# 256-token down products: the weight split one chunk further ahead, and in front of the drain and square of the chunk in between

### Which function is being tuned?

```python
def swiglu(x, w_gate, w_up, w_down):
    return (jax.nn.silu(x @ w_gate) * (x @ w_up)) @ w_down

h = h + swiglu(rms_norm(h, norm_ffn[l]), w_gate[l], w_up[l], w_down[l])
...
return rms_norm(h, norm_final)
```

### What was edited?

In the four 256-token down products both ACT and DVE run a new order: split 1 first; then for each chunk c split c+2 and only then the drain (or squares) of c. In the last two iterations the splits are those of the next product's chunks 0 and 1 (the second only if that product has a norm in front of it; none after the last product). The special placing at the end of `w_dn` half 1 (`soon`) falls away for this product. All instructions stay the same in kind, size and number; no buffer is added.

```diff
+    def staged_two_ahead(eng, pr, split, evac):
+
+        split(pr.base + 1, pr.loaded(1), (pr.base + 1) % RING, pr.size)
+
+        def body(c, slot, k, r):
+            split(c + 2, pr.loaded(k + 2, r), (slot + 2) % RING, pr.size)
+            evac(c, slot, k + RING * r)
+
+        chunk_loop(eng, pr.base, pr.n - 2, body, unroll=leads(pr.squares) or context_ahead(pr, 0))
+        for i in (pr.n - 2, pr.n - 1):
+            c = pr.base + i
+            if pr.ahead is not None and (i == pr.n - 2 or pr.ahead.norm):
+                q = i - (pr.n - 2)
+                split(pr.end + q, pr.ahead.loaded(q), (pr.end + q) % RING, pr.ahead.size)
+            evac(c, c % RING, i)
+
+    def two_ahead(pr):
+        return pr.kind == "down" and pr.tokens == S
...
-        staged(act, pr, split, evac, chained[pr.base], hi=True)
+        if two_ahead(pr):
+            staged_two_ahead(act, pr, split, evac)
+        else:
+            staged(act, pr, split, evac, chained[pr.base], hi=True)
...
-        staged(dve, pr, split, evac, chained[pr.base], lambda a: stream_drain(dve, a))
+        if two_ahead(pr):
+            staged_two_ahead(dve, pr, split, evac)
+        else:
+            staged(dve, pr, split, evac, chained[pr.base], lambda a: stream_drain(dve, a))
```

### Where does the old version spend its time?

One profiled execution on the slowest core, in us unless ns is written; L12 is line 12 of the kernel. 1 busy time (PEld: TensorE's weight loads), 2 busy tenths in 40 slices (PEclk: granted clock), 3 DMA queues, 4 the chain that ended last, 5 costly groups with the idle time before them and its releaser, 6 DMA issues.

```text
span 2208.5 us, 41625 instructions
## 1 busy us (share of the span) xinstructions
PE 2122.0 (96%) x18110; PEld 1820.5 (82%) x18110; DVE 1131.6 (51%) x1717; ACT 808.7 (37%) x1187; POOL 58.6 (3%) x59
## 2 busy tenths in 40 slices
PE   7997899999999999989999999999999999999998
PEld 7886699997888888867778888888888888789998
DVE  5654775567333335766473333355333347756555
ACT  5331454444221234236442222243222234355433
POOL 0000030000000000120000000000000000200000
PEclk9999899999999999999999999999999999999999
DMA  7516654544323214437522232232232225354553
GB/s 284 200 62 237 224 176 165 194 154 151 148 80 126 95 66 137 94 111 277 188 97 91 89 114 95 78 141 79 88 110 95 83 98 153 108 200 152 173 174 111
DMA packets 56626, 303.54 MB, mean 137 GB/s; under 512 B 13728, under 2 KB 17184, under 8 KB 27552
## 3 DMA queue, kind: packets, MB, share of 16 engines
q1 hardware_dynamic: 56480, 301.40, 39.7%
HBM read 300.33 MB, written 1.05 MB: 136 GB/s over the span
## 4 chain that ended last, share of the span: by engine, by line
PE 83%; DVE 10%; ACT 4%; issue 2%; DMA 1%; ACTq 0%; SPq 0%; DVEq 0%
PE ps L467 23%; PE ps L469 22%; PE ps L468 22%; DVE w_lo L454 3%; PE ps L496 2%; DVE a_lo L1260 1%; PE ps L2167 1%; ACT w_hi L448 1%; PE ps L2156 1%; PE ps L2148 1%; PE ps L1920 1%; ACT a_hi L1167 1%; DVE nrm L1274 1%; DVE mx L2259 1%; PE ps L589 1%
## 5 line engine op out<-in xcount | busy, mean ns | idle before, releaser
L467 PE MATMUL ps<-a_hi,w_hi 128*128 128x512 f32 (+1 forms) x2088 | 718.1, 344 | 3.4 <-DVE w_lo L454 3.4
L469 PE MATMUL ps<-a_hi,w_lo 128*128 128x512 f32 (+1 forms) x2088 | 712.6, 341 | 0.0
L468 PE MATMUL ps<-a_lo,w_hi 128*128 128x512 f32 (+1 forms) x2088 | 712.6, 341 | 0.0
L454 DVE TENSOR_TENSOR w_lo<-raw,w_hi 128x2048 fp32r<-128x2048 f32 (+2 forms) x230 | 469.6, 2045 | 163.7 <-ACT w_hi L448 163.2
L448 ACT ACTIVATE w_hi<-raw 128x2048 fp32r<-128x2048 f32 (+2 forms) x229 | 391.4, 1716 | 184.0 <-PE ps L469 172.5
L467 PEld LDWEIGHTS ps<-a_hi,w_hi 128*128 128x128 f32 x2088 | 396.4, 190 | 53.2 <-issue 3.7
L468 PEld LDWEIGHTS ps<-a_lo,w_hi 128*128 128x128 f32 x2088 | 396.5, 190 | 44.5
L469 PEld LDWEIGHTS ps<-a_hi,w_lo 128*128 128x128 f32 x2088 | 396.4, 190 | 44.5
L467 PE MATMUL ps<-ff_hi,w_hi 128*128 128x512 f32 (+1 forms) x880 | 306.9, 349 | 4.4 <-DVE w_lo L454 4.4
L468 PE MATMUL ps<-ff_lo,w_hi 128*128 128x512 f32 (+1 forms) x880 | 305.0, 347 | 0.0
L469 PE MATMUL ps<-ff_hi,w_lo 128*128 128x512 f32 (+1 forms) x880 | 304.9, 346 | 0.0
(11 more groups left out here) (402 smaller groups left out, 1949.4 us busy)
## 6 DMA issues: line engine op xcount, KB each, us to landing
raw<-in_w_gu SPq DMA_DIRECT2D x110, 1024.0 KB, 4.8
raw<-in_w_ada SPq DMA_DIRECT2D x72, 1024.0 KB, 5.2
raw<-in_w_dn SPq DMA_DIRECT2D x80, 704.0 KB, 4.1
raw<-in_w_in SPq DMA_DIRECT2D x26, 1024.0 KB, 5.4
raw<-in_w_out SPq DMA_DIRECT2D x12, 1024.0 KB, 4.9
direct<-in_w_cmp SPq DMA_DIRECT2D x4, 1024.0 KB, 7.1
h<-in_x SPq DMA_DIRECT2D x2, 1024.0 KB, 6.9
nb<-in_rpb SPq DMA_DIRECT2D x32, 64.0 KB, 6.9
```

The costliest lines, as they stand in the source:

```text
L454: nc.vector.tensor_tensor(w_lo[slot][:, cols], raw[b][:, cols], w_hi[slot][:, cols].bitcast(F32), ALU.subtract).then_inc(lo_ready if done ...
L467: nc.tensor.matmul(banks[m], w1, a1, start=start and k == 0, stop=False)
L468: nc.tensor.matmul(banks[m], w1, a2, start=False, stop=False)
L469: last = nc.tensor.matmul(banks[m], w2, a1, start=False, stop=stop and k == pr.kt - 1)
```

### How long did it take before?

| | |
|---|---|
| median of 3 runs | 2210.34 us (2210.2 to 2220.16) |
| the profiled execution | 2209.76 us |
| its span | 2208.5 us |
| PE matmul busy | 2122.0 us, 96% |
| DVE busy | 1131.6 us, 51% |
| ACT busy | 808.7 us, 37% |
| POOL busy | 58.6 us, 3% |
| TensorE clock granted, mean | 0.983 of full |

### Did it help?

The kernel needs nearly the same time, 0.21% more.

| | before | after |
|---|---|---|
| median of 22 runs each, taken in turn | 2212.14 us (2207.12 to 2220.16) | 2216.56 us (2208.0 to 2223.76) |
| ratio, with its 95% interval | | 1.0021 [1.0012, 1.003] |
| the profiled execution | 2209.76 us | 2215.6 us |
| its span | 2208.5 us | 2214.3 us |
| granted clock, mean | 0.983 | 0.980 |

The account below looks back on a forecast made before the run. A 4.51 us loop of ACT and DVE, not PE, was taken to pace `w_dn` half 1. Terms: 0 + 0 + 2.9 + 2.5 - 2.1 = +3.3 us on 2209.76; median 2213.5, range 2208.0 to 2217.5.

Parts of the forecast that it names:

- Halves 0, worth 0: Both halves 0: no square in the drains, so no loop; earlier splits hide behind PE's chunks, 0.0 us each.
- The loop stays 4.51: `w_dn` half 1: splitting two ahead leaves the round between ACT and DVE at 4.51 us a chunk.
- Rival A: `w_dn` half 1: the chunk in stock cures the waits, drains keep to PE; -6.9 us, 2203.4; chance 0.12.
- ACT's split behind the table load: End of `w_dn` half 1: the next chunk 1's split waits behind squares, lead and table load, starting at 505.33.
- The sums 2.9 later: Norm sums on PE behind `w_dn` half 1 start 2.9 us later; bounds 0 and 3.5.
- The wait of PE: Ahead of the sums behind `w_dn` half 1: PE is ready near 504.5 and idles some 7 us.
- The clock, +2.5: Between sums and spread behind `w_dn` half 1: PE's clock falls to 0.50 after its wait, costing 2.5 us.
- The last product, -2.1: `w_dn2_1` half 1: a chunk in stock lets PE start chunk 7 2.1 us earlier; bounds 0 and 2.6.
- Rival D: `w_dn2_1` half 1 stays paced by its loop, clock low through all 18 matmuls: +7.1 us, 2217.4; chance 0.08.
- rival B: Behind `w_dn` half 1: sums late as forecast, but PE's clock stays up; +0.8 us, 2211.1; chance 0.2.
- rival C: Only the last product gains; sums behind `w_dn` half 1 come as before; -2.1 us, 2208.2; chance 0.12.
- rival E: Down products: drains stand behind splits waiting for late loads; +12 us, 2222, at 10 us loads; chance 0.03.

Follow-up runs that it names:

- e1: Kernel after with the new order only in the two halves 0: 0.9999 against before, 2211.69 against 2212.07 us.
- e2: Kernel after with the new order only in `w_dn` half 1: 1.0027 against before, 2216.97 against 2212.07 us.
- e7: Kernel after with e6's order on ACT and DVE back in the order of before, one chunk ahead: 0.9985 against before, 2209.48 against 2212.77 us.
- e9: e8, with DVE in both half 1 products making chunk c+2's low part between drain c and its square's sum: 0.9959 against before, 2204.04 against 2212.34 us.
- e5: Kernel after with the square-root table load of `w_dn` half 1 moved behind ACT's last split: 1.0013 against before, 2215.6 against 2212.77 us.
- e6: Kernel after with ACT making both next-product splits ahead of chunk 6's squares, as before: 1.0007 against before, 2213.43 against 2212.77 us.
- e4: Kernel after with the first k tile of norm `0.0`'s product multiplied five times: 1.0019 against before, 2213.63 against 2212.07 us.
- e3: Kernel after with the new order only in `w_dn2_1` half 1: 0.9991 against before, 2210.07 against 2212.07 us.
- e10: Order of before everywhere, with the first k tile multiplied five times at norms `ffn` and `1.2`: 0.9992 against before, 2210.81 against 2212.34 us.
- e8: e7 with the first k tile multiplied five times at norms `ffn` and `1.2`: 0.9968 against before, 2205.37 against 2212.77 us.

### Why was the prediction right?

It said 2213.5 us for the median, against a before of 2210.34; measured were 2216.56 against 2212.14. The difference was put at +3.3 and is +4.4, with an interval of +2.7 to +6.6. The median itself came out 3.1 us above the forecast, and 1.8 of them are a shift of the kernel before, which three runs had put at 2210.34. That such a shift still left the result inside the range of 2208.0 to 2217.5 is partly luck. Step by step:

- **Halves 0, worth 0: shown.** Drains 3.96 apart after the earlier trace rows, and e1 alone changes nothing.
- **The loop stays 4.51: shown.** After and e2 have 4.52 and 4.51. Rival A said 3.96 for them. The Trainium skill, "Perfetto Trace Analysis", section "Optimization Strategy", says that repeating gaps can mean too few buffers for the next tile. Read as the cause here, it would have given rival A; but PE's gaps went with the chunk in stock and the drains kept their pace. e7 and e9 then shortened the loop to 4.22 and 3.96 with the same three buffers, by order alone.
- **The times inside `w_dn` half 1.** Predicted 474.07, 496.64, 502.36 and 509.48 for drains 0, 5, 6 and 7; measured 473.93, 496.51, 502.22 and 509.44. All but the last are 0.13 to 0.14 early, as this execution's chunk 1 is (472.61 against 472.75).
- **ACT's split behind the table load: shown.** Predicted at 505.33, measured at 505.31. The agreement to 0.02 is luck: from drain 6 it is 3.09 us against 2.97, since the small activation behind the load stood only in the upper bound of this term, and the early drains hide it. e5 takes the load away from in front of it and gets 1.5 of 2.8 us back, e6 takes the whole order back and gets all but 0.07. The Trainium skill, "ScalarE: Activation LUTs", section "What ACT_TABLE_LOAD costs", would have put about 1.4 us of drain on top. The load after is again 1.28 us and ends at 505.19, and the split starts 0.12 behind that.
- **The sums 2.9 later: right.** +2.79.
- **The wait of PE: 7 us forecast, 5.50 found.** The step had `w_ada` landing in time; PE waited 1.17 us for it, and its work in front of the sums ended at 511.49 - 5.50 = 505.99, not near 504.5. The trace of before could have told: there PE took up `w_ada` 6.2 us after DVE was done with the raw buffer (499.71 to 505.95), after it was 6.4 (496.59 to 502.97). The length of this wait enters no term of the sum.
- **The clock, +2.5: the mechanism shown, the size short by 0.5.** The step took half of a stretch of some 5 us at the low level, a length guessed from one row of another norm. In this execution the cost was 3.00: the clock is 0.50 from the sums up to 516 and 0.76 from 516 to 520, by my estimate some 6.4 us at the low level, half of which is 3.2. e4 keeps PE busy and the 3.00 are gone. Across the traces the same fall costs from 1.6 to 3.0, so 2.5 lay in the middle of what single executions show, and that was chance.
- **The last product, -2.1: right.** -2.14, and -2.14 in e3. The step read the loop's pace from one interval of 3.99 us; the 4.66 beside it, with their waits for PE, it did not show. Rival D, which denied it, fell; rival B (full clock) fell with the windows; rival C was half right, its gain is there but not its unharmed sums.
- **Loads (rival E): no sign.** No drain and no chunk waited for a load in the down products of after; it was not tried with slower loads.

The sum of the steps was 3.3, of the measured stretches 3.65. What is left of the medians' 4.4 lies within its interval.

### What carries over to other kernels?

Before adding stock between two engines, look at what stands ahead of the *slow* instruction in program order: if the engine that waits does so for another engine that waits for it, write the round down with its times, and move the independent work into the gap (0.88 us of waiting for the square, taken up by a low part of 1.62), since moving it further ahead alone did not help. Where one instruction ends a stretch, trace every queue that it passes at the very end too; two engines that each look two ahead can put a table load in front of the one split on which the last drain hangs. And an engine made faster in front of an unchanged wait only waits longer, which on PE has a second price in clock.

### What did the runs show of the hardware?

- **PE's clock falls after quite short waits, and the cost is not fixed.** In front of the same sums of norm `0.0`, waits of 5.50 (after), 5.58 (e2), 4.07 (e5) and 2.86 us (e6) cost 3.0, 2.1, 2.9 and 1.6 us between sums and spread; 1.29 (e4) and 0.32 us (e10) cost nothing. The longest wait was not the dearest. All four had also waited 1.1 to 1.2 us for `w_ada` a few us earlier, but so had before (1.22), where the clock stayed at 1.00. What counts is how much of the low stretch lies behind the sums. In e2 the clock was 0.50 from 504 to 508 and 0.68 from 508 to 512, with the sums at 506.00; after had 0.50 from 508 to 516 and 0.76 beyond, with the sums at 511.49; e6 had 1.00, 0.67 and 0.90 over the three windows from 508 on, with the sums at 511.27.
- **A wait of the same length may or may not bring it.** At norm `ffn` PE waits 2.43 us in after and in e2, and 2.44 in e3 and e5. In e2 and e5 the clock stays at 1.00 and sums to spread takes 1.98 us. In after and e3 the clock is 0.50 in the 4 us from the sums on and it takes 3.58.
- **The same fall may last longer or shorter.** At norm `0.2` PE waits 2.11 or 2.12 us in every trace, and behind it the clock falls in all twelve. From sums to spread it takes 5.3 us in seven of them (before, e2, e3, e6, e7, e8, e9) and 6.5 to 6.9 in the other five (after, e1, e4, e5, e10), whatever the edit. The windows in which the spread lies, of before and of after (the spread at 1122.46 and at 1131.46):

```profile
1120.00:1124.00 4.00, 4.00 (x16) 3.25 (x15) 0.94 (x3) 0.95 (x3) 0.00 (x0) 0.71 0.02 6
```

```profile
1128.00:1132.00 4.00, 4.00 (x12) 3.07 (x11) 0.00 (x0) 0.50 (x1) 0.00 (x0) 0.50 0.01 4
```

These 1.2 us are a part of the difference between the two spans that lies outside the change's stretches. I take them, without having shown it, for a part of the spread of single executions, 2208.0 to 2223.76 us for the kernel after.

- **Matmuls whose result is thrown away can pay.** With 24 of them in front of the sums, norm `0.0` took 3.0 us less from sums to spread (e4 against after) and norm `1.2` 0.9 to 1.6 less (e8 against e7, e10 against before). At `ffn` it was 1.6 to 1.7 less, but two traces got there without them.
